# A trunk layer with 16 experts: each token's second expert adds, normalises and scatters its own row

## What was changed

- The group lists, their table and their gathers go. Within a group the earlier of a token's two experts scatters only the rows that another expert will finish (already times the token's weight) to slots_y, and the later one gathers its partner's rows, adds them, the residual and its own product, normalises, and scatters the finished rows to the output. Experts 0, 4, 8, 12 only hand on; 3, 7, 11, 15 only finish; the other eight do both.
- slots_y is zeroed during the first projection, by 16 transfers of 512 KB from ScalarE's queue.
- The table stage gets two more masks (of_choice, at_slot2) and one product of 20 matmul records (r_tab2) in place of the group ranks.
- There are three weight buffers instead of two, and five buffers of gathered rows instead of four.
- In the first product blocks of 128x128 of w_gu are stationary and the 128 tokens move, so the hidden rows come out turned and their transposes go. The token's weight is applied after w_dn, no longer to the hidden rows.
- The filler ahead of the experts is 3 products instead of 6. The last result takes its mean and variance from bn_stats on VectorE.

```diff
 # GpSimd
+            def rows_in(e):
+                if e >= XB:
+                    if (e - XB) % 4:
+                        pool.wait_ge(S["y_t"], results(e - XB))
+                    else:
+                        pool.wait_ge(S["x_t"], e - XB + 1)
+                pool.indirect_dma_start(xb[e % XB], None, x1_rows[:, :], ...block_tokens[:, e:e + 1]...).then_inc(ld_xb[e % XB], 16)
+            def partial_out(e):
+                n = partials(e)
+                pool.wait_ge(S["x_y"], 2 * n)
+                if e % 4:
+                    pool.wait_ge(ld_p[(results(e) - 1) % 2], 16 * ((results(e) + 1) // 2))
+                pool.indirect_dma_start(slots_y[:, :], ...block_rows..., yb[(n - 1) % 2], None, ...).then_inc(st_w[(n - 1) % 2], 16)
+            def partner_in(e):
+                n, z = partials(e - 1), results(e) - 1
+                pool.wait_ge(st_w[0], 16 * ((n + 1) // 2))
+                pool.wait_ge(st_w[1], 16 * (n // 2))
...
+                pool.indirect_dma_start(pr[z % 2], None, slots_y[:, :], ...).then_inc(ld_p[z % 2], 16)
+            def result_out(e):
+                z = results(e) - 1
+                pool.wait_ge(S["y_out"], z + 1)
+                pool.indirect_dma_start(a["o_y"][:, :], ..., pr[z % 2], None, ...).then_inc(st_o[z % 2], 16)
...
+            for e in range(EXPERTS):
+                if e % 4 < 3:
+                    partial_out(e)
+                if e + XB < EXPERTS:
+                    rows_in(e + XB)
+                if (e + 1) % 4:
+                    partner_in(e + 1)
+                if e % 4:
+                    result_out(e)
 # SyncE
+            for e in range(SETS, EXPERTS):
+                sp.wait_ge(S["x_gu"], e - 2)
+                gate_up(e, weight_set(e), ld_e)
+                sp.wait_ge(S["x_dn"], 2 * (e - 2))
+                down(e, weight_set(e), ld_f)
 # ScalarE
+                if 5 <= j < 13:
+                    if j == 5:
+                        act.wait_ge(S["j_zero"], 1)
+                    for e in range(2 * (j - 5), 2 * (j - 4)):
+                        act.dma_start(slots_y[e * CAP:(e + 1) * CAP].rearrange("p (k w) -> p k w", w=256),
+                                      bc_mid(states[:, 0].rearrange("p k w -> p (k w)"), 4)).then_inc(S["st_zero"], 16)
...
+            def partial(e):
...
+                for q in range(2):
+                    act.wait_ge(S["x_dn"], 2 * e + q + 1)
+                    A(yb[n % 2][:, q * 512:(q + 1) * 512], ps[:, 4 + 2 * (e % 2) + q], ACT.Copy,
+                      scale=slot_w[:, e:e + 1]).then_inc(S["x_y"], 1)
+            def deviation(e):
+                z = results(e) - 1
+                act.wait_ge(S["y_z"], z + 1)
+                o(A(squares, pr[z % 2], ACT.Square, ..., accum_out=y_ssq[:, z:z + 1]))
+                A(y_ssq[:, z:z + 1], y_ssq[:, z:z + 1], ACT.Sqrt, bias=LN_EPS).then_inc(S["y_sq"], 1)
+            turned(0)
+            for e in range(EXPERTS):
+                if e and (e - 1) % 4:
+                    deviation(e - 1)
+                silu_gate(e)
+                if e + 1 < EXPERTS:
+                    turned(e + 1)
+                if e % 4 < 3:
+                    partial(e)
 # VectorE
+            def hidden(e):
+                dve.wait_ge(S["x_silu"], e + 1)
+                dve.wait_ge(S["x_gu"], e + 1)
+                TT(hTs.rearrange("p f t -> p (f t)"), hs, ps[:, 3, 0:FF], ALU.mult).then_inc(S["x_h"], 1)
+            def with_partner(e):
+                z = results(e) - 1
+                dve.wait_ge(ld_p[z % 2], 16 * (z // 2 + 1))
+                dve.wait_ge(ld_xb[e % XB], 16 * (e // XB + 1))
+                o(STT(pr[z % 2], xb[e % XB], ALPHA, pr[z % 2], ALU.mult, ALU.add), S["y_t"])
+            def result(e):
+                z, b = results(e) - 1, 4 + 2 * (e % 2)
+                dve.wait_ge(S["x_dn"], 2 * e + 2)
+                if e % 4 < 3:
+                    dve.wait_ge(S["x_y"], 2 * partials(e))
+                y = pr[z % 2].rearrange("p (q t) -> p q t", q=2)
+                o(STT(y, ps[:, b:b + 2], slot_w[:, e:e + 1], y, ALU.mult, ALU.add, accum_out=y_total[:, z:z + 1]))
+                o(TT(y_mean[:, z], y_total[:, z:z + 1].to_broadcast([P, 2]), moment, ALU.mult), S["y_z"])
+            def normalised(e):
...
+                dve.wait_ge(S["y_sq"], z + 1)
+                dve.wait_ge(S["ld_ln2"], 32)
+                o(v.reciprocal(y_ssq[:, z:z + 1], y_ssq[:, z:z + 1]))
+                o(STT(y, y, y_mean[:, z, 0:1], lnp[2], ALU.add, ALU.mult))
+                o(STT(y, y, y_ssq[:, z:z + 1], lnp[3], ALU.mult, ALU.add), S["y_out"])
...
+            for e in range(EXPERTS):
+                if e and (e - 1) % 4:
+                    result(e - 1)
+                    normalised(e - 1)
+                hidden(e)
+                if e + 1 < EXPERTS:
+                    turned(e + 1)
+                if e % 4:
+                    with_partner(e)
+            final_result()
 # TensorE
+            def gate_up(e):
+                s, x = weight_set(e), e % 2
...
+                for u in range(2):
+                    for f in range(2):
+                        at = (2 * u + f) * P
+                        for k in range(KD):
+                            last = mm(ps[:, 2 + u, f * P:(f + 1) * P], wgu[s][:, k, at:at + P], xbT[x][:, k],
+                                      start=(k == 0), stop=(k == KD - 1))
+                    last.then_inc(S[("x_g", "x_gu")[u]], 1)
...
+            block_in(0)
+            for e in range(EXPERTS):
+                gate_up(e)
+                if e + 1 < EXPERTS:
+                    block_in(e + 1)
+                down(e)
```

More of the change, by code:

```diff
@@ L111, in own_order, with results, partials, weight_set @@
     return o, mark
+def results(e):
+    return e + 1 - (e + 4) // 4
+def partials(e):
+    return e + 1 - (e + 1) // 4
+def weight_set(e):
+    return (e + 1) % SETS
 def step_kernel(nc, a):
@@ L233, in step_kernel @@
         (x1T, rt, _) = carve_all(rX, 0, [KD, T], [RT])
-        wgu = [carve(rU, i * 6144, KD, 2 * FF)[0] for i in range(2)]
-        wdn = [carve(rU, i * 6144 + 4096, 2, D)[0] for i in range(2)]
+        sets_at = ((rU, 0), (rU, 6144), (rH, 5120))
+        wgu = [carve(r, at, KD, 2 * FF)[0] for r, at in sets_at]
+        wdn = [carve(r, at + 4096, 2, D)[0] for r, at in sets_at]
         x1_rows = nc.dram_tensor("x1_rows", (T, D), F32, kind="Internal").ap()
-        slots_y = [nc.dram_tensor(f"slots_y{g}", (n * CAP, D), F32, kind="Internal").ap() for g, n in enumerate((4, 4, 4, 3, 1))]
@@ L240, in step_kernel @@
[L240 to L246, removed]
@@ L254, in step_kernel @@
-        ln1_g, _ = carve(rX, slots_end + D, D)
+        slots_y = nc.dram_tensor("slots_y", (EXPERTS * CAP, D), F32, kind="Internal").ap()
+        (xbT0, xbT1, hs, hTs, pr0, _) = carve_all(rM, 0, [KD, P], [KD, P], [FF], [2, P], [D])
+        xbT = [xbT0, xbT1]
+        xb = [carve(r, at, D)[0] for r, at in ((rU, 12288), (rU, 13312), (rX, 6400), (rX, 7424), (rG, 4 * D))]
+        yb = [carve(rG, at, D)[0] for at in (2 * D, 3 * D)]
+        pr = [pr0, carve(sel, 0, D)[0]]
+        squares = carve(rH, 11264, D)[0]
@@ L460, in _ @@
             sp.wait_ge(S["o_x"], HALVES_OUT + 1)
-            down(0, 0, ld_f)
-            gate_up(1, 1, ld_e)
-            down(1, 1, ld_f)
+            for e in range(2):
+                gate_up(e, weight_set(e), ld_e)
+                down(e, weight_set(e), ld_f)
+            down(2, weight_set(2), ld_f)
             sp.wait_ge(S["o_x1"], NT)
-            gate_up(0, 0, ld_e)
+            gate_up(2, weight_set(2), ld_e)
             for i in range(2):
                 sp.dma_start(lnp[2 + i], a["ln"][2 + i:3 + i, :].to_broadcast([P, D])).then_inc(S["ld_ln2"], 16)
[L469 to L485, removed]
+            for e in range(SETS, EXPERTS):
+                sp.wait_ge(S["x_gu"], e - 2)
+                gate_up(e, weight_set(e), ld_e)
+                sp.wait_ge(S["x_dn"], 2 * (e - 2))
+                down(e, weight_set(e), ld_f)
             most = sp.value_load(idx[0:1, 2 * NT:], min_val=0, max_val=T)
@@ L610, in group_rows @@
[L610 to L633, removed]
-            pool.wait_ge(S["vec_stage"], AFTER["r_slots"])
[L635 to L644, removed]
-                        group_rows(g, b, k)
-                if g < GROUPS - 2:
-                    for e in range(4 * g + 8, 4 * g + 11):
-                        block_rows(e)
-                    for b in range(2):
-                        group_out(g, b)
-                    block_rows(4 * g + 11)
@@ new lines, in result_out @@
+            def result_out(e):
+                z = results(e) - 1
+                pool.wait_ge(S["y_out"], z + 1)
+                pool.indirect_dma_start(a["o_y"][:, :], bass.IndirectOffsetOnAxis(block_rows[:, EXPERTS + e:EXPERTS + e + 1], 0),
+                                        pr[z % 2], None, bounds_check=T - 1, oob_is_err=False).then_inc(st_o[z % 2], 16)
+            for e in range(XB):
```

(120 more changed lines are left out.)

228 lines of the change are left out of this document (70 added, 158 removed).

## The program it belongs to

```python
x = layer_norm(DN_ALPHA * x + mix @ lp['w_out'], lp['ln1_g'], lp['ln1_b'])
m = hier_moe(x, ...)
x = layer_norm(DN_ALPHA * x + m, lp['ln2_g'], lp['ln2_b'])

def hier_moe(x, wg, bg, we, be, w_gate, w_up, w_down):
    pg = jax.nn.softmax((xt @ wg).astype(F32) + bg, axis=-1)
    gp, gi = lax.top_k(pg, 1)                      # one of 4 groups
    le = ((xt @ we).astype(F32) + be).reshape(T, N_EXPERT_GROUPS, EXPERTS_PER_GROUP)
    le = jnp.take_along_axis(le, gi[:, :, None], axis=1)[:, 0]
    ep, ei = lax.top_k(jax.nn.softmax(le, axis=-1), TOP_K_IN_GROUP)   # two of its 4 experts
    wts = gp * ep / jnp.sum(ep, -1, keepdims=True)
    ...
    for e in range(N_EXPERTS):                     # 16
        h = jax.nn.silu(xt @ w_gate[e]) * (xt @ w_up[e])     # 1024 -> 256
        y = y + combine[:, e:e + 1] * (h @ w_down[e]).astype(F32)   # 256 -> 1024
```

## Where the time went without the edit

| | |
|---|---|
| median of 3 runs | 744.65 us (740.02 to 752.45) |
| the profiled execution, its span | 765.6 us |
| PE (TensorE) busy | 669.7 us, 87% |
| DVE (VectorE) busy | 370.8 us, 48% |
| ACT (ScalarE) busy | 195.3 us, 26% |
| POOL (GpSimd) busy | 114.8 us, 15% |
| chain that ended last, by engine | PE 66%, DVE 16%, DMA 11% |

### One profiled run, no edit

The page is one execution under the profiler, slowest core; times in us unless marked ns, Lnnn a source line. Parts: engine busy times, 40 slices in busy tenths (PEclk is TensorE's granted clock), DMA queues, the critical chain, the costliest instruction groups (busy, mean ns, idle before and its releaser), DMA issues.

```text
span 765.6 us, 12998 instructions
## 1 busy us (share of the span) xinstructions
PE 669.7 (87%) x5500; PEld 450.3 (59%) x5500; DVE 370.8 (48%) x655; ACT 195.3 (26%) x381; POOL 114.8 (15%) x148
## 2 busy tenths in 40 slices
PE   2999998799999997888989999999999498995950
PEld 2787776577777567888865556564544243542420
DVE  0407999435557855667664554371212143241244
ACT  0203100456172642332523134201100031030021
POOL 1000000000001016455230000022003003112023
PEclk9999999999999999999999999769999799899885
DMA  9312212121102202000350002563899749799342
GB/s 310 84 55 67 76 55 57 27 83 55 52 6 80 93 2 86 4 4 4 117 204 2 8 8 99 219 268 125 307 328 345 325 174 386 279 335 386 120 140 83
DMA packets 33596, 104.40 MB, mean 136 GB/s; under 512 B 13872, under 2 KB 17072, under 8 KB 29184
## 3 DMA queue, kind: packets, MB, share of 16 engines
q1 hardware_dynamic: 19480, 76.85, 28.8%
q10 hardware_dynamic: 7848, 14.86, 5.3%
q0 software_dynamic: 6208, 11.82, 4.2%
HBM read 97.23 MB, written 16.51 MB: 149 GB/s over the span
## 4 chain that ended last, share of the span: by engine, by line
PE 66%; DVE 16%; DMA 11%; issue 3%; ACT 2%; POOL 1%; POOLq 0%; SPq 0%; DVEq 0%
PE ps L1753 17%; PE ps L2383 11%; PE ps L2119 7%; DVE r_unit L1076 7%; PE ps L2392 5%; DMA r_proj<-x_rows,block_tokens 4%; DMA r_unit<-x_rows,block_tokens 2%; PE ps L1976 2%; PE ps L1960 2%; DVE r_unit L1092 2%; PE ps L2361 2%; DMA slots_y<-mix 2%; DMA r_x<-in_xT 2%; PE ps L2155 1%; DMA r_unit<-slots_y,of_pos 1%
## 5 line engine op out<-in xcount | busy, mean ns | idle before, releaser
L1753 PE MATMUL ps<-r_x 128*128 128x288 f32 x800 | 199.0, 411 | 13.7 <-DMA r_x<-in_xT 13.7
L1753 PEld LDWEIGHTS ps<-r_x 128*128 128x128 f32 x800 | 153.5, 193 | 57.3 <-issue 15.2
L2383 PE MATMUL ps<-r_unit,mix 128*128 128x512 f32 x256 | 117.9, 616 | 0.0
L2383 PEld LDWEIGHTS ps<-r_unit,mix 128*128 128x128 f32 x256 | 49.8, 200 | 56.9 <-issue 56.9
L2392 PE MATMUL ps<-r_unit,mix 128*128 128x512 f32 x128 | 57.6, 593 | 1.4 <-DVE mix L1606 1.4
L1076 DVE SCALAR_TENSOR_TENSOR r_unit<-r_unit,par 128x606 f32<-128x606 f32 x60 | 51.0, 850 | 2.1
L1617 DVE SCALAR_TENSOR_TENSOR mix<-r_proj,r_x,ps 128x256 f32<-128x256 f32 x16 | 7.7, 480 | 87.7 <-ACT r_proj L991 74.0
L779 ACT COPY r_proj<-ps 128x288 f32<-128x288 f32 x25 | 10.0, 398 | 130.7 <-PE ps L1753 130.7
L2392 PEld LDWEIGHTS ps<-r_unit,mix 128*128 128x128 f32 x128 | 24.3, 190 | 31.8 <-issue 30.1
L527 POOL MEMSET r_unit<- 128x2048 f32 x1 | 1.8, 1809 | 242.8 <-DVE r_unit L1179 242.8
L1282 DVE STREAM_TRANSPOSE r_unit<-r_unit 128x256 f32<-128x256 f32 (+1 forms) x40 | 17.3, 441 | 38.2 <-ACT r_unit L852 37.9
(11 more groups left out here) (404 smaller groups left out, 1036.2 us busy)
## 6 DMA issues: line engine op xcount, KB each, us to landing
r_unit<-in_w_gu SPq DMA_DIRECT2D x16, 2048.0 KB, 9.9
r_unit<-in_w_dn SPq DMA_DIRECT2D x16, 1024.0 KB, 10.5
r_x<-in_w_in SPq DMA_DIRECT2D x25, 512.0 KB, 3.5
slots_y<-mix ACTq DMA_DIRECT2D x16, 512.0 KB, 9.0
r_x<-in_xT SPq DMA_DIRECT2D x2, 1152.0 KB, 13.8
r_proj<-in_x_tok SPq DMA_DIRECT2D x4, 512.0 KB, 8.3
x_rows<-r_proj ACTq DMA_DIRECT2D x4, 512.0 KB, 3.0
r_unit<-in_w_out SPq DMA_DIRECT2D x3, 512.0 KB, 5.8
```

The lines of the kernel that those rows point to most:

```text
L1753: last = mm(ps[:, 2 * (j % 2) + h, 0:HALF], wring[j % RING][:, k], xT[:, k, h * HALF:(h + 1) * HALF], start=(k == 0), stop=(k == KD - 1))
L2383: last = mm(ps[:, 2 + x], xbT[x][:, k], wgu[x][:, k], start=(k == 0), stop=(k == KD - 1))
```

## Expected

TensorE was taken to set the experts' pace, about 11.4 us each, plus row stalls and a tail. Savings of 20 (tail), 3 (transposes) and 8 us (stalls less new waits), 31 us, took 744.65 to about 713 us, range 693 to 738.

## Timing with the edit

Run time went up by 3.0%.

The changed kernel took 768.44 us (median of 5 runs, 765.51 to 777.14) against 750.94 us (5 runs) for the kernel before, measured beside it: a ratio of 1.030, with a 95% interval of 1.025 to 1.035. It is 3% slower; about 4% faster was forecast. The profiled execution after took 777.14 us (span 775.3 us), that of before had a span of 765.6 us; the span of before lies 14.7 us above its median time, that of after 6.9 us, so the difference of the spans, 9.7 us, understates the loss of 17.5 us between the medians. The ratios are taken from undisturbed executions and need not equal the quotient of the medians, and the profiled execution after is itself a disturbed one (granted clock 0.938 against 0.948 to 0.952 in the other four).

A forecast was written before the change was run, and what follows sets the result against it.

The forecast's parts named there:

- The tail: From the last product's end to the span's end: 31.5 us before, about 11 us after, 20 us less.
- The first product: TensorE, each expert: keeps its 6.87 us, as loads of fresh 128x128 weights fit just behind the columns.
- the transposes of the hidden rows: TensorE, each expert: the transposes that go save 0.2 us an expert, 3 us in all.
- Filler and table work: Ahead of the experts: the shorter filler saves 2 us and the longer table work costs about as much.
- The stalls of before: Experts' stage: stalls for gathered rows, about 25 us, become 15 to 20 us.
- The new waits: VectorE finishes a row ahead of the next hidden product: TensorE loses 0.5 to 1.5 us in most experts, about 10 us.
- The strongest way to the other side: Partner rows' scatter, gather, sum 4 us too long in 12 experts: 48 us, about 762 us; slower by over 2%: 0.06.

## Looking back

### Why the prediction was wrong

**The main cause.** The changed kernel is slower because each finishing expert waits for a round trip of rows through device memory that is longer than the expert beside it. The expert before scatters its rows, the scatter must land, the gather goes out, and its rows arrive; VectorE waits for them in order, then needs 8.5 us to add them and finish that expert (a sum, ScalarE's squares and root, two passes), and only then makes the hidden product that TensorE's second product stands waiting for. In the profile this costs 39.8 us of standing still, in six long waits of 4.7 to 8.6 us and some short ones, and 16.5 us in second products at a granted clock of 0.56 to 0.64 of 2.4 GHz right after the long ones: 56.3 us in 242 us of experts. With gather and scatter cut loose from each other (the gathers read a second tensor that nothing writes any more, as many bytes move) the kernel took 736.3 us, where the changed kernel on the same chip took 771.7 us (at another time, when the kernel before was 5 us slower too), and TensorE's waits fell from 39.4 to 15.4 us; with only the scatter's wait for the gather cut it took 774.4 us. So it is the gather's wait for the scatter.

**Why the trip is that long.** The weights share the DMA engines. With the weights of thirteen experts left out and every wait kept, the kernel took 725.6 us, and scatter plus gather took 7.2 us instead of 17.5 us. The cadence makes it worse: a gather often goes out about when TensorE ends a first product, which is when the next 2048 KB of weights are issued. In the profile, gathers within 3 us of such an issue (2.4 us behind it to 0.9 us ahead of it) took 7.3 to 10.3 us, the others 4.1 us at most. Further ahead of the weights they fared better: issued 2.2 to 2.5 us before them they took 3.5 to 4.4 us in a kernel that finishes an expert only after the next hidden product, and issued 2.5 to 3.0 us before them 4.8 to 6.9 us in the one that is cut loose, but for one that took 16.8 us.

The Trainium skill, DMA: Bandwidth & Descriptors, section Queues, rings and completion order, says that each DMA engine goes round the queues it has work for, a packet at a time. By this rule, as an estimate: the queue of gathers and scatters moved 7488 packets in 52 transfers, 144 each; a packet of the weights' queue held 47.91 MB / 4588 = 10.4 KB; if each of the 144 lets one of those pass, 1.5 MB go by, 5.0 us at the 300 GB/s of the stretch in which the first slow gather ran. The size agrees with this case's trace, 9.5 us against 4.0 us, 5.5 us more; no run here changes the packets, so that the delay comes about in this way is not shown.

**The tail: the new one right, the old one misread.** I put the new tail at about 11 us, and it is 11.5 us. But the 31.5 us of before were counted from the end of expert 14's second product at 734.1 us. That of expert 15 ends at 739.4 us, so the old tail was 26.2 us, and the change takes 14.7 us off it, not 20 us.

**The first product: right in kind, a little small.** I said that it keeps its 6.87 us, because fresh 128x128 weights load in 106 ns and 128 columns take 107 ns. It takes 7.14 us, 112 ns a record. That is 0.27 us more for an expert, 4.3 us in all, and it uses up the 3.5 us that the transposes of the hidden rows gave back.

**Filler and table work: nearly right.** The shorter filler and the longer table work were to cancel; the experts start 2.1 us later, of which 1.0 us is there before the tables (the last tile's output product starts at 480.04 instead of 479.03 us).

**The stalls of before: gone, but of uncertain size in the timed runs.** The forecast says that about 25 us of waits for gathered rows become 15 to 20 us; the 8 us in its sum come out only if 15 to 20 us are won and about 10 us lost to new waits. In the profile all 24.8 us are gone, and with them 9.2 us of slow work that followed them, which the sum left out. But I took them from an execution of 765.6 us and off a median of 744.65 us, 21 us less. If the rest of the kernel took as long in those timed runs, they can't all have held so much; no trace of them shows it. The median itself was 750.94 us with two more runs.

**The new waits: the step that failed.** I allowed 0.5 to 1.5 us in most experts, about 10 us, for the finishing work ahead of the hidden product, and left the trip of the partner's rows out of the sum: they were only to "go out and come back within little over one expert". The trip and the finishing had to be added to each other. In the first long wait 1.6 us pass from the end of one expert's second product (535.39 us) to its scatter, 17.5 us to the partner's rows, and 8.9 us to the end of the hidden product of two experts on: 28.0 us. TensorE's own work between the same two points is 19.5 us (two first products of 7.14 us, two turnings of 0.87 us, one second product of 3.47 us), and the difference, 8.5 us, is the wait of 8.56 us. The strongest way to the other side named this mechanism and 48 us, but being slower by over 2% got 0.06; the waits and the slow products after them measure 56.3 us. I had the evidence at hand: results of 512 KB took 9.67 us to land in the chain of before, and gathers 7.7 to 8.5 us in the median, in the same traffic. Two such transfers in a row are already 17 us; with 8 us of finishing behind them that is 25 us, for 19.5 us of TensorE's work.

**The clock: not in the sum.** The profile of before shows it already, with 8.48 to 8.74 us for a first product of 6.87 us after each of its three waits. Each of the six waits of 4.7 to 8.6 us costs 2.2 to 3.1 us again. Shorter ones varied: three of 2.7 to 3.1 us cost 1.8 us each with the squares left out (granted clock 0.67 in the product after), while two of 2.9 and 3.1 us cost 0.2 us each with the finishing moved (granted clock 1.00).

The accounts close on the two profiles. Experts before: 739.4 - 519.8 = 219.6 us, less 24.8 us of waits for rows, 9.2 us of slow work after them and 1.4 us of waiting ahead of the last product, 184.2 us. Experts after: 763.84 - 521.95 = 241.9 us, less 56.3 us, 185.6 us. So the bare work grew by 1.4 us (3 us less were forecast), the waits and the clock's share by 56.3 - 35.4 = 20.9 us, the start by 2.1 us, and the tail fell by 14.7 us: 9.7 us, the measured difference of the spans.

**Without the trip the forecast is still missed by 23 us.** The kernel cut loose took 736.3 us, inside the range but far above 713 us. In its profile TensorE still waits 15.4 us ahead of the second products, 10.5 us of it for one late gather; the tail's gain is 5 us smaller than forecast, and the bare work did not shrink.

**Either half of the waits is worth less than the whole.** With the finishing moved behind the next hidden product, and everything computed, the kernel took 751.6 us; with ScalarE's squares and root left out, 749.9 us. The second shortens only what follows the landing, the first also issues the gathers earlier and lengthens the tail to 17.1 us, and in the medians they give back 20 to 22 us (by the ratios to the kernel before, measured beside each, only 0.3% and 1.4%), with waits of 17.6 and 14.6 us left of 39.4 us; cutting the trip gives 35 us. ScalarE's part is 2.88 us an expert, of which a table load is 1.28 us, and another 1.28 us follows for the next function. The Trainium skill, ScalarE: Activation LUTs, section Table sets: the hidden batching unit, advises to batch calls by table set, and this case's trace agrees that each change of set has its load. The Trainium skill, same page and section, puts a load at about 2.7 us; here it takes 1.28 us and ScalarE's next instruction starts 0.02 us or less behind it, and the measurement decides.

### What to carry to other kernels

When one iteration hands rows to the next through device memory, write down the whole loop from product to product, with both transfers at the landing times that the profile shows beside the heavy traffic, and the work of the in-order engine that follows the landing; if that is longer than the iterations it spans, the wait is the likely case, not a risk. Put what the next product needs ahead of such a wait in every engine's order, and issue the small urgent transfer before the big one that can wait. Take the size of waits that you hope to win from an execution whose time is near the median, and add to every wait of TensorE what the lower clock costs after it.

### What the runs showed that I had not expected

- Small gathers beside 2 MB of weights came in two kinds in the changed kernel's profile, 3.2 to 4.1 us and 7.3 to 10.3 us, by when they were issued; in the kernel cut loose eleven took 4.8 to 6.9 us and one 16.8 us.
- A product of 64 records of 128 columns with fresh weights each runs at 112 ns a record, though the router's records of 20 columns with fresh weights run at 106 ns and the columns alone are 107 ns: the two don't hide behind each other entirely.
- A second, tighter order of waits (scatter behind the landing of the expert's own gather) cost nothing measurable: 774.4 us without it, 771.7 us with it.
